# A decoder layer on eight cores: x also handed over feature-major, and modulated from SBUF without TensorE transposes

### What does this kernel compute?

```python
mod = silu(c) @ w_ada + b_ada
sh1, sc1, g1, sh2, sc2, g2 = split(mod, 6)
h = x * (1.0 + sc1) + sh1                  # (B, S, 1024), feature-wise scale and shift
q, k, v_a, z = split(h @ w_in, [512, 1024, 1536])
a = diff_attention(q, k, v_a, lam)         # causal, 4 heads, two softmax maps each
a = rms_norm(a, subln_g) * (1.0 - lam_init)
u, vs = split(gelu(z), 2)
g_out = u * (w_s @ layer_norm(vs) + b_s)   # chunks of 128 tokens
mixed = concat([a, g_out]) @ w_out
x = layer_norm(alpha * x + (1.0 + g1) * mixed)
h = x * (1.0 + sc2) + sh2
f = (silu(h @ w_gate) * (h @ w_up)) @ w_down
x = layer_norm(alpha * x + (1.0 + g2) * f)
```

### What does the change do?

The host hands over x also transposed, as `xsT` with the features first. A new load brings a position's 512 tokens of it into the same 2 MB of `xt`, four transfers of two feature tiles each, in runs of 2 KB per partition and tile. A new `modulate` scales and shifts from there into `hT`, with no transposes and no PSUM. In the K/V pass VectorE and ScalarE take turns at it (before: ScalarE alone); in the first slot it is VectorE, as before; in the seven later slots it is VectorE, where it was ScalarE. The second half of the kernel still reads token-major `xs`.

```diff
+    xsT = din("xsT", [D, SEQ])
...
+        xTt = xt_all[:, :].rearrange("p (k n) -> p k n", k=8)
+        xsTv = xsT.rearrange("(k p) n -> p k n", p=128)
+
+        def load_xT_tile(pos, q="sp"):
+            for c in range(4):
+                S.dma(q, "xt%d" % c, lambda e, c=c: e.dma_start(out=xTt[:, 2 * c:2 * c + 2, :],
+                                                               in_=xsTv[:, 2 * c:2 * c + 2, pos * 512:(pos + 1) * 512]),
+                      writes=["xt%d" % c])
+
+        def modulate(engines, kcs=range(8)):
+            for kc in kcs:
+                eng = engines[kc % len(engines)]
+                if eng == "act":
+                    S.op("act", lambda e, kc=kc: e.activation(out=hT[:, kc, :], in_=xTt[:, kc, :], func=AF.Identity,
+                                                             bias=sh1c[:, kc:kc + 1], scale=sc1c[:, kc:kc + 1]),
+                         reads=["xt%d" % (kc // 2), "cols"], writes=[("hT", kc)])
+                else:
+                    S.op("dve", lambda e, kc=kc: e.tensor_scalar(out=hT[:, kc, :], in0=xTt[:, kc, :],
+                                                                scalar1=sc1c[:, kc:kc + 1], scalar2=sh1c[:, kc:kc + 1],
+                                                                op0=ALU.mult, op1=ALU.add),
+                         reads=["xt%d" % (kc // 2), "cols"], writes=[("hT", kc)])
...
-            load_x_tile(pos)
+            load_xT_tile(pos)
...
-            transpose_mod([x[:, :] for x in xt], xkeys, sc1c, sh1c, P0_TP, ["act"], kcs=range(0, 4))
+            modulate(["dve", "act"], range(0, 4))
...
-            transpose_mod([x[:, :] for x in xt], xkeys, sc1c, sh1c, P0_TP, ["act"], kcs=range(4, 8))
+            modulate(["dve", "act"], range(4, 8))
...
-            transpose_mod([x[:, :] for x in xt], xkeys, sc1c, sh1c, GEN, evac)
+            modulate(evac)
...
-                load_x_tile(2 * (j - 1))
+                load_xT_tile(2 * (j - 1))
...
-        load_x_tile(2 * (nslot_a - 1))
+        load_xT_tile(2 * (nslot_a - 1))
...
-                slot_pre(j - 1, ["act"])
+                slot_pre(j - 1, ["dve"])
...
+        m["xsT"] = np.ascontiguousarray(xs.T)
```

### Where does the old version spend its time?

One profiled execution on the slowest core, in us unless ns is written; L12 is line 12 of the kernel. 1 busy time (PEld: TensorE's weight loads), 2 busy tenths in 40 slices (PEclk: granted clock), 3 DMA queues, 4 the chain that ended last, 5 costly groups with the idle time before them and its releaser, 6 DMA issues.

```text
span 3501.2 us, 52113 instructions; the slowest of 8 cores (3477.0 to 3501.2 us)
## 1 busy us (share of the span) xinstructions
PE 2811.0 (80%) x19468; PEld 1477.5 (42%) x19468; DVE 987.6 (28%) x1904; ACT 1657.5 (47%) x1821; POOL 398.1 (11%) x484
## 2 busy tenths in 40 slices
PE   1488878888888887878878787498898989889895
PEld 0244434444444444444444444243343434334342
DVE  3222221011110201211312245423434344343433
ACT  0133328887788788788787876111111112111110
POOL 1243311000100200200202022100000000000000
PEclk9799999999999999999999999799999999999997
DMA  6666541001100100200101010543545545354542
GB/s 157 184 198 220 197 147 33 10 13 29 34 18 10 57 10 18 57 9 18 49 1 49 1 49 25 168 130 108 184 139 160 157 158 177 116 173 144 166 137 74
DMA packets 227724, 331.28 MB, mean 95 GB/s; under 512 B 8595, under 2 KB 193683, under 8 KB 226966
## 3 DMA queue, kind: packets, MB, share of 16 engines
q1 hardware_dynamic: 200886, 239.31, 21.6%
q0 software_dynamic: 26592, 88.63, 8.9%
HBM read 320.05 MB, written 41.42 MB: 103 GB/s over the span
## 4 chain that ended last, share of the span: by engine, by line
PE 54%; ACT 21%; issue 8%; DVE 7%; DMA 7%; POOL 3%; ACTq 1%; SPq 0%; DVEq 0%; POOLq 0%
ACT hT L715 18%; PE pst L460 17%; PE pst L728 10%; PE pst L923 9%; PE pst L710 6%; DMA scrA<-w_down 5%; PE pst L469 3%; ACT hT L443 2%; PE pst L590 2%; PE pst L661 2%; PE pst L436 1%; POOL scrA L486 1%; PE pst L873 1%; DMA xt_all<-w_spatial 1%; DMA wraw<-wo_b 1%
## 5 line engine op out<-in xcount | busy, mean ns | idle before, releaser
L715 ACT ACTIVATE hT<-pst,small 128x1024 bf16<-128x1024 f32 (+3 forms) x1024 | 1052.4, 1071 | 212.7 <-PE pst L710 177.1
L728 PE MATMUL pst<-arena,hT 128*128 128x129 bf16 x8832 | 690.2, 220 | 286.1 <-ACT hT L715 256.3
L728 PEld LDWEIGHTS pst<-arena,hT 128*128 128x128 bf16 x8832 | 524.5, 97 | 740.9 <-issue 731.0
L443 ACT ACTIVATE hT<-pst,cols 128x512 bf16<-128x512 f32 x216 | 152.7, 780 | 490.8 <-PE pst L436 490.3
L747 DVE COPY scrA<-pst 128x387 f32<-128x387 f32 x32 | 17.9, 560 | 1092.4 <-PE pst L728 1092.4
L460 PE MATMUL pst<-hT,scrA 128*128 128x512 bf16 x1408 | 316.1, 380 | 7.3 <-DVE hT L447 7.0
L710 PE MATMUL pst<-scrA,KT 128*128 128x512 bf16 x1024 | 307.7, 384 | 7.0 <-ACT wraw L598 7.0
L710 PE MATMUL pst<-wraw,KT 128*128 128x512 bf16 x1024 | 301.5, 379 | 0.0
L903 ACT ACTIVATE arena<-pst 128x512 f32<-128x512 f32 x176 | 101.5, 592 | 341.3 <-PE pst L460 286.4
L460 PEld LDWEIGHTS pst<-hT,scrA 128*128 128x128 bf16 x1408 | 137.6, 98 | 174.9 <-issue 13.5
L905 DVE TENSOR_TENSOR arena<-pst,arena 128x512 bf16<-128x512 f32 x176 | 118.8, 688 | 314.0 <-PE pst L460 308.2
(11 more groups left out here) (151 smaller groups left out, 2910.1 us busy)
## 6 DMA issues: line engine op xcount, KB each, us to landing
xt_all<-xs SPq DMA_DIRECT2D x96, 512.0 KB, 6.2
scrA<-wg_b SPq DMA_DIRECT2D x27, 1024.0 KB, 5.8
xt_all<-wi_b SPq DMA_DIRECT2D x16, 1024.0 KB, 6.9
scrA<-wd_b SPq DMA_DIRECT2D x16, 1024.0 KB, 5.4
arena<-wu_b SPq DMA_DIRECT2D x14, 1024.0 KB, 6.3
scrA<-wu_b SPq DMA_DIRECT2D x13, 1024.0 KB, 6.5
wraw<-wg_b SPq DMA_DIRECT2D x13, 1024.0 KB, 5.4
wraw<-wu_b SPq DMA_DIRECT2D x13, 1024.0 KB, 6.6
```

The costliest lines, as they stand in the source:

```text
L443: S.op("act", lambda e, kc=kc, bk=bk: e.activation(out=dst[:, kc, :], in_=ps[bk][:, :], func=AF.Identity, bias=shc[:, kc:kc + 1], scale=sc ...
L715: S.op("act", lambda e: e.activation(out=PT2[pti][:, :, c0:512], in_=S2[sb][:, :, c0:512], func=AF.Exp, bias=bias, scale=0.125), reads=S2K ...
L728: r = e.matmul(out=o, lhsT=PT2[pti][:, m, tb * 128:(tb + 1) * 128], rhs=Vt[:, kb, h, 0:129], start=(kb == 0 and (m * 4 + tb) % 3 == 0), st ...
```

### How fast was the old version?

| what | value |
|---|---|
| two timed runs | 3509.07 and 3758.86 us, median 3633.96 us |
| the profiled execution: time, span of its slowest core | 3502.71 us, 3501.2 us |
| cores of that execution | 3477.0 to 3501.2 us, granted clock 0.960 to 0.967 |
| busy share TensorE, ScalarE, VectorE, GpSimd | 80%, 47%, 28%, 11% |
| K/V pass | 108 to 497 us |
| slots with attention | 497 to about 2180 us |
| DMA | 331.28 MB, mean 95 GB/s |

### What happened to the run time?

Run time went up by 2.2%.

The changed kernel is slower: 1.022 times the kernel before, 95% interval 1.0194 to 1.0246. Its runs took 3575.61 to 3604.30 us, those of before 3501.06 to 3509.32 us. Other runs met the slower condition of the chip: they are left out of every time and ratio from here on, so the medians over all runs (3583.31 and 3556.59 us) are not to be compared, and the profiles of the second and third experiments, taken in such an execution, are read on the four cores that it spared. The profiled execution took 3576.86 us, 74.2 us more than that of before (3502.71 us).

What follows compares the result with a forecast made beforehand. It took GpSimd's serial load chain to bound the K/V pass and VectorE's queue to delay the slot transitions: -7 +50 +5 -3 = +45 us on 3509 us, about 3554 us. It predicted 3552 us, range 3495 to 3598 us.

Steps and rivals of the forecast that it cites:

- +50 us for the queue: Seven transitions between slots: modulation waits behind the last head's epilogue on VectorE, V projection starts 7.2 us later.
- +5 us for the granted clock: Seven transitions between slots: some 5 us more for TensorE's granted clock after the longer idle.
- -3 us: First slot: with no epilogue before it, saves about 3 us.
- The step that failed: K/V pass: GpSimd's serial load chain untouched, last transfer at 467.01 us, pass ends near 490 instead of 497, 7 saved.
- the 3 to 5 us allowed: Between slots: eight modulations of 512 columns on VectorE were to take 3 to 5 us.
- an estimate of 0.4: VectorE modulation from SBUF: 512 columns estimated at 0.4 us, as 1024 columns took 0.74 us.
- the 94 us that the prediction gave to TensorE's path: K/V pass: 5.9 us less per position, some 94 us over 16 positions, if TensorE set the pace.
- the prediction's bound: K/V pass: GpSimd's serial chain (load, multiply, store, two small buffers) sets the pace, so only 7 us are saved.
- The reverse case that the prediction named: K/V pass: w_down chain speeds up or is partly TensorE-paced; 60 to 90 us saved against 50 lost, about 3485 us.

Runs made afterwards that it cites:

- second and third experiments: Second: changed kernel with all modulation on ScalarE, ratio 0.9981. Third: kernel before with only the seven later slots' modulation moved from ScalarE to VectorE, ratio 1.016.

### Why was the prediction right on the loss between slots and wrong on the K/V pass?

The main cause is the engine that the change chose for the modulation between the slots, not the new source of x. The modulation went from ScalarE to VectorE, whose queue still holds the 9.3 us epilogue of the last attention head at that point, so the V projection of the next slot starts 13.8 us behind the last PV matmul (exponentials times V) instead of 6.2. Seven such intervals are 62.4 us longer, of 74.1 us in all. With this one word changed in the kernel before, and its transposes kept, the kernel took 1.016 times as long (1.011 to 1.021), and the same stretch was 63.7 us longer. With the word put back in the changed kernel the stretch fell from 1676.8 to 1619.0 us (before: 1614.5), and the kernel took 3517.05 and 3521.65 us in two runs.

Point by point:

- Between the slots the prediction said +50 us for the queue and +5 us for the granted clock, from a start 7.2 us later. It measured 7.6 us later and +62.4 us in all. The mechanism and nearly the size were right. The seven gaps grew by 53.1 us in sum. The term for the clock was too small: the seven V projections from the first slot's to the seventh's took 10.4 us more (65.0 against 54.5). Their 32 matmuls take 7.07 us at the higher level; in the seven transitions they took 8.7 to 10.0 us after the change, and before it 8.6 to 8.8 us in four of the seven.
- The first slot, with no epilogue ahead of it, was given -3 us and gained 7.6. The four transfers of x now land one after the other, and each is modulated on arrival; before, all 32 transposes came behind the 9 us load and took 5.65 us, and the evictions after them.
- The step that failed is the K/V pass. The prediction said that GpSimd's chain of loads, which paces the pass, stays as it is, that the modulation there is ready about 1.5 us after the V projection, and that the pass ends 7 us sooner. In the changed kernel K's first half waited 2.0 to 15.6 us for the modulation from the second position on (7.1 us in the mean, core 6), and the chain did not stay as it was: GpSimd issued its last transfer at 478.16 us instead of 467.01 on the profiles' slowest cores, and at 467.0 instead of 460.2 us in the mean over eight. The pass ended 17.9 us later on the profiles' slowest cores and 12.2 us later in the mean over the eight cores (492.3 to 504.5). With +12 in place of -7 in its sum, the prediction would have come to 3509 + 12 + 50 + 5 - 3 = 3573 us.
- What it overlooked is the same thing that it saw between the slots: VectorE's queue. At most positions the accumulation steps over `w_ada` (they add up the later parts of `mod`) stand in it ahead of the modulation, and they wait for loads that GpSimd's queue issues. The change gave half of the modulation to VectorE, and the prediction read the price of an instruction there and not what stands in front of it. By the timeline of core 6, in the 106.5 us that K's first half waited for VectorE, VectorE spent some 32 us in the steps, 30 us waiting for their loads, 31 us in the modulation and 12 us with V's last eviction. At the three of these 15 waits with no such step ahead, TensorE waited 2.0, 3.3 and 2.0 us; at the other twelve, 4.3 to 15.6 us.
- The size per instruction was off as well, though eight in a row fell within the 3 to 5 us allowed (4.31). Alone, a tile took 0.53 us on VectorE, against an estimate of 0.4; with a multiply of GpSimd running it took far longer, as the rows below show.

One position of the K/V pass of the changed kernel, core 6, by its timeline, and the issue of GpSimd's last transfer of the pass:

```profile
351.04 0.69 DVE L577 CAST arena<-pst 128x512 bf16<-128x512 f32 x1 [2.76 <-PE pst L470]
352.10 1.28 DVE L353 SCALAR_TENSOR_TENSOR scrA<-scrA,small 128x1024 f32<-128x1024 f32 x1 [0.36 <-DMA scrA<-w_ada]
353.55 1.28 DVE L353 SCALAR_TENSOR_TENSOR scrA<-scrA,small 128x1024 f32<-128x1024 f32 x1 [0.17 <-DVE scrA L353]
354.75 4.05 DVE L493 TENSOR_SCALAR hT<-xt_all,cols 128x512 bf16<-128x512 f32 x4
354.82 2.33 POOL L508 TENSOR_TENSOR scrA<-scrA 128x1024 bf16<-128x1024 f32 x1 [6.73 <-DMA scrA<-w_down]
...
358.15 5.72 PE L541 MATMUL pst<-hT,wraw 128*128 128x512 bf16 x16 [7.21 <-DVE hT L493]
...
478.16 0.51 POOL L358 DMA_DIRECT2D scrA<-b_ada  x1
```

The V projection ended near 350.9. V's last eviction (L577), two steps (L353) and two modulated tiles follow in one queue, and TensorE waits 7.2 us, where before it waited 1.4 us in front of each half of K, with transposes in between. Then the 16 matmuls of K's first half take 5.72 us where before they took 3.61: the granted clock averaged 0.82 of full speed from 109 to 465 us, against 0.96 before, and the weight loads of that group start 0.43 us apart, the pace of the lower level. Over the whole pass K's 512 matmuls took 147.5 us of TensorE on core 6, where before they took 117.2 on core 7: the clock alone takes back 30 of the 94 us that the prediction gave to TensorE's path.

With all modulation on ScalarE the pass ended at 484.0 us in the mean of four cores, and the kernel took 0.998 of the time before (0.9967 to 0.9996). The pass is 8 us shorter than before, against the 7 of the prediction, although the modulation was ready 3.2 to 3.5 us after the V projection and not 1.5. GpSimd issued its last transfer at 457.6 us there, before at 460.2. So the prediction's bound fits once VectorE has none of the modulation: leaving out the transposes shortened the pass by little, as GpSimd's chain hardly moved. That 8 and 7 us agree so closely is in part luck, since the cores of this one execution ended the pass up to 21 us apart. In this run the feature-major loads in 2 KB runs cost nothing that shows.

The reverse case that the prediction named, a K/V pass 60 to 90 us shorter, did not come even with ScalarE alone.

What stays open: that VectorE's share in the modulation cost the pass its 12 us is shown, since the loss went with it; how they arise is not. Of the 12.2 us, 6.8 had arisen by GpSimd's last transfer and 5.4 behind it. How much is the order in VectorE's queue, how much the clock after longer idling, how much GpSimd's multiply holding VectorE up, and why the chain's own loads took longer (GpSimd waited 214 us for them in the mean, before 206) was not separated. Moving the accumulation steps behind the modulation left the pass within the scatter (501.4 us): the eviction of K then waited behind the steps, and GpSimd's last transfer came 12.5 us later still. Nothing was run that takes one of the four away alone.

### What carries over to other kernels?

When work moves to another engine, its place in that engine's queue prices it, not its duration: list what stands ahead of it at that moment and what that waits for. Here 4.3 us on VectorE cost more than 5.8 us on ScalarE, which was free. Taking work off TensorE gives little in a stretch that another chain paces, and what TensorE then idles it may pay back at the lower clock.

### What did the runs show of the hardware that was not expected?

- A VectorE `tensor_scalar` from fp32 in SBUF to bf16, 128 x 512, took 0.53 us alone (median 537 ns, least 529) and up to 2.69 us beside GpSimd: 23 of the 128 took over 0.56 us, and 22 of these ran while GpSimd worked. In the rows of 351 to 358 us above the first two tiles took 3.15 us by the chain of waits, while GpSimd multiplied from 354.82 to 357.15. The Trainium skill, page "SBUF — State Buffer", section "SBUF: two separate sides", says that a VectorE operation in a two-port mode, or with two inputs in SBUF against a GpSimd one that reads SBUF, and GpSimd share a port pair that one of them holds for a whole instruction while the other is blocked. The trace agrees with a block of that kind: VectorE's two tiles ended 0.75 us behind GpSimd's multiply, little more than one tile takes alone. In which mode the modulation ran, no run here shows.
- ScalarE modulated a tile from SBUF in 0.80 us, eight of them in 5.75 us; from PSUM eight took 5.46 us in the transition of before. SBUF as the source saved ScalarE nothing.
- TensorE's granted clock was at its lower level (1.2 GHz) at the start of each V projection that followed 5 to 14 us of idling. The Trainium skill, page "TensorE: Matmul & The Clock Gate", section "What's actually happening", puts an idle array at that level. The trace agrees, by the 0.43 us between weight loads there and 0.22 us (7.07 us over 32) where TensorE had been busy. Before the change four of the seven V projections behind a transition ran in part at the lower level too, behind 4.3 us of transposes and 2.1 us of idling.
- Transposes bring the clock up too. In front of the first slot of the kernel before, TensorE had idled 13.6 us; the granted clock was 0.50 of full speed in the first 3.9 us of the 32 transposes (509.1 to 513.0 us) and 0.96 in the rest (513.0 to 514.75), and the V projection behind them took 7.07 us. In the changed kernel, behind 13.8 us of idling and without transposes, the clock was 0.50 in the first 5.9 us of the same V projection, and it took 10.0 us.
